# Eight weight slots instead of nine, an earlier load of the mixer's constants, and a subtraction moved to GpSimd, in a two-block transformer kernel

### What does this kernel compute?

```python
def first_block(x, c, ctx, c_ctx, w_mod, b_mod, g_norm1, g_norm2, w_in_even, ...):
    for i in range(DEPTH):                      # DEPTH = 2
        m_lat = adaln(c, w_mod[i], b_mod[i])
        h = modulate(x, g_norm1[i], m_lat[..., 0, :], m_lat[..., 1, :])
...
        if i % 2 == 0:
            y, yc = even_mixer(h, hc, ...)
        else:
            y = pool_mixer(h, w_in_odd[o], w_pool_grp[o], s_pool[o])
        x = x + m_lat[..., 2, :] * y
        h = modulate(x, g_norm2[i], m_lat[..., 3, :], m_lat[..., 4, :])
        x = x + m_lat[..., 5, :] * ec_moe(h, w_router[i], w_exp_gate[i], w_exp_up[i], w_exp_down[i])
    return rmsnorm(x, g_final)
```

### Which lines change?

- The ring has eight slots; the ninth is gone, and both expert stages and `w_in_odd` use one order of slots.
- XH and XL get memory of their own. The band and the group weights are put into that place, and ScalarE's queue loads all three constants of the pool mixer in the first expert stage, once the last rows are gathered; before, SyncE's queue loaded them after the two `w_in_odd` loads.
- ScalarE makes XH as soon as XN is there, ahead of the softmax exponential; GpSimd subtracts it to give XL, where VectorE did so after the choice of tokens.
- In `pe_rest` and `dve_rest` the gathered rows come ahead of the index and value columns.
- The router's constant (shift row times router) is summed by sixteen products on TensorE, where VectorE multiplied and reduced and one product added up the partitions.
- The final gain row is loaded ahead of the second expert stage; before, behind it.

```diff
--- before.py
+++ after.py
...
-        self.extra = self.M.n - 3 * SLOT
-        self.R = Ring([ring[:, i, :] for i in range(6)] + [self.M.at(f"ring{i}", self.M.n - i * SLOT, (SLOT,)) for i in (2, 1, 3)], self.E)
+        self.extra = self.M.n - 2 * SLOT
+        self.R = Ring([ring[:, i, :] for i in range(6)] + [self.M.at(f"ring{i}", self.extra + i * SLOT, (SLOT,)) for i in range(2)], self.E)
         self.ps = ctx.enter_context(nc.psum_tensor("ps", [128, 8, 512], F32))
...
         ps, free = S.B.take((1, 7), ("rconst",), ("mod_dve", "rconst"))
-        w.wait_ge(*(E.at(*f) for f in free), E.at("mod_dve", "shifted", 1))
-        e.matmul(ps[:, 0:32], S.ones, S.PR[:, 1, 0:32], start=True, stop=True, skip_group_check=True).then_inc(*E.up("mod_pe", "rconst"))
+        w.wait_ge(*(E.at(*f) for f in free), *E.end("routers"), E.at("mod_dve", "column", 23))
+        for i in range(2):
+            ins = mm(e, ps[:, 16 * i:16 * i + 16], [(S.colm[i][:, 24 + k, 0:1].broadcast_to([128, 128]), S.router[i][:, k, :]) for k in range(8)])
+        ins.then_inc(*E.up("mod_pe", "rconst"))
         yield
...
             yield
-        self.dve_shifted(v, w)
         for which in range(2):
...
-    def dve_shifted(self, v, w):
-        S, E = self.S, self.S.E
-        part = [S.PR[:, 0, 128 * i:128 * i + 128].rearrange("p (k e) -> p k e", k=8) for i in range(2)]
-        w.wait_ge(*E.end("routers"), E.last("mod_dve"), E.at("mod_pe", "turned", 23))
-        for i in range(2):
-            ins = v.tensor_tensor(part[i], S.router[i], S.colm[i][:, 24:32, 0:1].broadcast_to([128, 8, 16]), ALU.mult)
-        ins.then_inc(*E.up("mod_dve", "terms"))
-        w.wait_ge(E.at("mod_dve", "terms"))
-        for i in range(2):
-            v.tensor_reduce(S.PR[:, 1, 16 * i:16 * i + 16], part[i].rearrange("p k e -> p e k"), AX, ALU.add).then_inc(*E.up("mod_dve", "shifted", i))
...
-MOE = ("moe_pe", "moe_dve", "moe_act")
+MOE = ("moe_pe", "moe_dve", "moe_act", "moe_pool")
 class Moe:
-    SLOTS = (0, 3, 4, 5, 1, 2, 6, 7, 8), (4, 5, 1, 2, 6, 7, 0, 3, 8)
+    SLOTS = (0, 3, 4, 5, 1, 2, 6, 7)
...
         M.top = S.after_first
-        at_xs = M.top
         self.XS = M.take("XS", 8, 512)
-        self.CUR, self.MI = M.at("CUR", at_xs, (4, 256)), M.at("MI", at_xs + 1024, (16, 32))
-        self.REP = M.at("REP", at_xs + 7 * 512 + 128, (2, 128))
...
         self.HT = M.take("moe_HT", 8, 256)
-        self.XL, self.XH = M.at("XL", at_x, (2, D), F32R), M.at("XH", at_h, (2, D), F32R)
         self.GR = M.at("GR", at_x, (16, 256))
-        self.GX = S.gate[:, 0, :]
+        self.CUR, self.MI, self.REP = M.at("CUR", at_h, (4, 256)), M.at("MI", at_h + 1024, (16, 32)), M.at("REP", at_h + 1536, (2, 128))
+        self.GX = M.at("GX", at_x, (D,))
+        at_b = M.top
+        self.XH, self.XL = M.take("XH", 2, D, dt=F32R), M.take("XL", 2, D, dt=F32R)
         self.at_small = M.top
...
-        self.BD = M.at("band", S.extra, (4, 2, 256))
-        self.WG = M.at("w_group", S.extra + 2048, (4, 2, 256))
+        self.BD = M.at("band", at_b, (4, 2, 256))
+        self.WG = M.at("w_group", at_b + 2048, (4, 2, 256))
         self.SPG = S.gate[:, 0, :]
...
             ps, free = B.take((0, 1), ("rows", i, hf), (("moe_act", "moe_dve")[hf], "rows", i))
-            w.wait_ge(*(E.at(*f) for f in free), E.at("moe_dve", "pick", i, 0), E.at("moe_dve", "xl", i, 1))
+            w.wait_ge(*(E.at(*f) for f in free), E.at("moe_dve", "pick", i, 0), E.at("moe_pool", "xl", i, 1))
             mm(e, ps, [(self.PN[:, t, 0:128], x[:, t, 512 * hf:512 * hf + 512]) for t in range(2) for x in (self.XH, self.XL)]).then_inc(
...
         S, E, B, r = self.S, self.S.E, self.S.B, slice(0, 16)
+        for k in range(8):
+            ps, free = B.take((4, 5, 6, 7), ("xs", i, k), (self.by(k), "xs", i, k))
+            w.wait_ge(*(E.at(*f) for f in free), E.at("moe_dve", "pick", i, 1))
+            mm(e, ps[:, 0:384], [(every8(x[:, t, :], k), self.PN[:, t, 128:512]) for t in range(2) for x in (self.XH, self.XL)]).then_inc(
+                *E.up("moe_pe", "xs", i, k))
         for what in ("index", "value"):
...
             e.transpose(ps[:, 0:16], self.REP[r, int(what == "value"), :], S.ident[r, 0:16]).then_inc(*E.up("moe_pe", what, i))
-        for k in range(8):
-            ps, free = B.take((6, 7, 4, 5), ("xs", i, k), (self.by(k), "xs", i, k))
-            w.wait_ge(*(E.at(*f) for f in free), E.at("moe_dve", "pick", i, 1))
-            mm(e, ps[:, 0:384], [(every8(x[:, t, :], k), self.PN[:, t, 128:512]) for t in range(2) for x in (self.XH, self.XL)]).then_inc(
-                *E.up("moe_pe", "xs", i, k))
...
         self.dve_repeat(v, w, i, "value", self.VL)
-        for t in range(2):
-            self.dve_low(v, w, i, t)
         w.wait_ge(E.at("moe_pe", "tokens", i))
...
-    def dve_low(self, v, w, i, t):
-        E = self.S.E
-        w.wait_ge(E.at("moe_act", "xh", i, t))
-        v.tensor_tensor(self.XL[:, t, :], self.XN[:, t, :], self.XH[:, t, :].bitcast(F32), ALU.subtract).then_inc(*E.up("moe_dve", "xl", i, t))
...
         A, C = S.scale_of(i, 1), S.shift_of(i, 1)
+        for k in range(1, 8, 2):
+            w.wait_ge(E.at("moe_pe", "xs", i, k))
+            v.tensor_scalar(self.XS[:, k, 128:512], B.of("xs", i, k)[:, 0:384], A(k, 0), C(k, 0), ALU.mult, ALU.add).then_inc(*E.up("moe_dve", "xs", i, k))
         w.wait_ge(E.at("moe_pe", "index", i))
...
         v.tensor_copy(self.VCOL, B.of("value", i)[:, 0:16]).then_inc(*E.up("moe_dve", "value", i))
-        for k in range(1, 8, 2):
-            w.wait_ge(E.at("moe_pe", "xs", i, k))
-            v.tensor_scalar(self.XS[:, k, 128:512], B.of("xs", i, k)[:, 0:384], A(k, 0), C(k, 0), ALU.mult, ALU.add).then_inc(*E.up("moe_dve", "xs", i, k))
...
         a.activation(stat[:, 20:21], S.onecol, ACT.Exp).then_inc(*E.up("moe_act"))
+        for t in range(2):
+            w.wait_ge(E.at("moe_dve", "xn", i, t))
+            a.activation(self.XH[:, t, :], self.XN[:, t, :], ACT.Copy).then_inc(*E.up("moe_act", "xh", i, t))
         w.wait_ge(E.at("moe_dve", "max", i))
...
         ins.then_inc(*E.up("moe_act", "exp", i))
-        for t in range(2):
-            self.act_high(a, w, i, t)
         w.wait_ge(E.at("moe_pe", "rows", i, 0))
...
             a.activation(self.XS[:, k, 128:512], B.of("xs", i, k)[:, 0:384], ACT.Identity, scale=A(k, 0), bias=C(k, 0)).then_inc(*E.up("moe_act", "xs", i, k))
+        if i == 0:
+            w.wait_ge(E.at("moe_dve", "gr", 0), E.at("moe_pe", "xs", 0, 7))
+            I = S.I
+            a.dma_start(self.BD, I["k_band"].rearrange("p (a b c) -> p a b c", a=4, b=2)).then_inc(*E.up("pool_const", by=16))
+            a.dma_start(self.WG, I["w_pool_grp"][0].rearrange("g (k p) n -> p g k n", p=128)).then_inc(*E.up("pool_const", by=16))
+            a.dma_start(self.SPG, I["s_pool"][0:1, :].broadcast_to([128, D])).then_inc(*E.up("pool_const", by=16))
         for n in range(1, 16):
...
-    def act_high(self, a, w, i, t):
-        E = self.S.E
-        w.wait_ge(E.at("moe_dve", "xn", i, t), E.at("moe_pe", "logits", i))
-        a.activation(self.XH[:, t, :], self.XN[:, t, :], ACT.Copy).then_inc(*E.up("moe_act", "xh", i, t))
...
+    def pool(self, g, w, i):
+        E = self.S.E
+        for t in range(2):
+            w.wait_ge(E.at("moe_act", "xh", i, t))
+            g.tensor_tensor(self.XL[:, t, :], self.XN[:, t, :], self.XH[:, t, :].bitcast(F32), ALU.subtract).then_inc(*E.up("moe_pool", "xl", i, t))
...
     def sp(self, sp, w):
-        S, E, I, m = self.S, self.S.E, self.S.I, self.moe
         for half in range(2):
-            sp_columns(S, sp, w, Moe.SLOTS[1], ("odd", half), I["w_in_odd"][0], half * 512, 512)
-        _, before, _ = S.R.take((8,), ("pool",))
-        w.wait_ge(E.at("used", before), E.at("moe_pe", "first", 0, 1))
-        sp.dma_start(m.SPG, I["s_pool"][0:1, :].broadcast_to([128, D])).then_inc(*E.up("pool_const", by=16))
-        sp.dma_start(m.BD, I["k_band"].rearrange("p (a b c) -> p a b c", a=4, b=2)).then_inc(*E.up("pool_const", by=16))
-        sp.dma_start(m.WG, I["w_pool_grp"][0].rearrange("g (k p) n -> p g k n", p=128)).then_inc(*E.up("pool_const", by=16))
+            sp_columns(self.S, sp, w, Moe.SLOTS, ("odd", half), self.S.I["w_in_odd"][0], half * 512, 512)
...
                 ins.then_inc(*E.up("mix_pe", "map", t, g2))
-        E.alias("mix_pe", "used", ("pool",))
...
         S, E = self.S, self.S.E
-        w.wait_ge(E.at("moe_pe", "first", 1, 1))
+        w.wait_ge(E.at("mix_dve", "scaled", 3))
         a.dma_start(self.g, S.I["g_final"].rearrange("(a n) -> a n", a=1).broadcast_to([128, D])).then_inc(*E.up("g_final", by=16))
...
         self.mix.act(a, w)
+        self.norm.load(a, w)
         self.moe.act(a, w, 1)
-        self.norm.load(a, w)
...
         self.even.pool(g, w)
+        for i in range(2):
+            self.moe.pool(g, w, i)
         w.wait_ge(*E.end("fin_dve"))
```

(6 more changed lines are left out.)

### Where does the old version spend its time?

How to read it: one execution, slowest core, us unless ns; L and a number is a source line. 1 busy time by engine, 2 the same in 40 slices (tenths; PEclk the granted TensorE clock), 3 DMA queues, 4 the chain that set the end, 5 groups by cost and what they waited for, 6 DMA issues and landing times.

```text
span 2508.1 us, 36050 instructions
## 1 busy us (share of the span) xinstructions
PE 2096.1 (84%) x16276; PEld 1503.0 (60%) x16276; DVE 915.6 (37%) x1324; ACT 740.3 (30%) x1126; POOL 94.4 (4%) x136
## 2 busy tenths in 40 slices
PE   5997886666667876566659999989999999999999
PEld 3764542222223532222229989968988988878997
DVE  4655430000002410000025447566445444444533
ACT  4433310000001200000025446346445444354542
POOL 2100000000000000000000101000100100000110
PEclk9999988888889897878889999989999999999999
DMA  8369789999999599999994444306555555435552
GB/s 285 134 235 386 306 378 427 428 428 428 427 425 365 222 427 427 429 427 427 428 380 158 164 151 162 108 29 206 165 202 178 184 201 193 169 134 170 174 172 97
DMA packets 200025, 679.28 MB, mean 271 GB/s; under 512 B 7952, under 2 KB 101296, under 8 KB 175552
## 3 DMA queue, kind: packets, MB, share of 16 engines
q1 hardware_dynamic: 196656, 667.12, 68.2%
q0 software_dynamic: 2496, 7.24, 0.8%
q10 hardware_dynamic: 720, 2.62, 0.3%
HBM read 675.90 MB, written 1.05 MB: 270 GB/s over the span
## 4 chain that ended last, share of the span: by engine, by line
PE 56%; DMA 34%; DVE 5%; ACT 3%; SPq 1%; issue 1%; DVEq 0%; ACTq 0%
PE ps L253 45%; DMA ring<-in_w_exp_gate 14%; DMA ring<-in_w_exp_up 8%; DMA ring<-in_w_exp_down 7%; DMA ring<-in_w_mod 4%; PE ps L1869 2%; PE ps L2647 2%; DVE ring_r L679 1%; PE ps L782 1%; PE ps L611 1%; DMA ring<-in_ffn_wgu 1%; ACT ring_r L670 1%; SPq L698 1%; DMA w_group<-in_w_pool_grp 1%; PE ps L1884 1%
## 5 line engine op out<-in xcount | busy, mean ns | idle before, releaser
L253 PE MATMUL ps<-HH,ring_r 128*128 128x256 f32 x2720 | 538.5, 282 | 2.7 <-DVE ret_V L3470 2.2
L253 PEld LDWEIGHTS ps<-HH,ring_r 128*128 128x128 f32 x2720 | 436.4, 189 | 6.5 <-DVE ret_V L3470 2.7
L1869 PE MATMUL ps<-ring,XS 128*32 128x256 f32 x4096 | 297.1, 442 | 150.5 <-DMA ring<-in_w_exp_gate 108.7
L679 DVE TENSOR_TENSOR ring_r<-ring,ring_r 128x2048 fp32r<-128x2048 f32 (+2 forms) x150 | 320.8, 2178 | 193.8 <-ACT ring_r L670 193.8
L1869 PEld LDWEIGHTS ps<-ring,XS 128*32 128x32 f32 x4096 | 138.8, 124 | 335.3 <-DMA ring<-in_w_exp_gate 162.0
L253 PE MATMUL ps<-HL,ring_r 128*128 128x256 f32 x1136 | 319.5, 281 | 0.0
L670 ACT ACTIVATE ring_r<-ring 128x2048 fp32r<-128x2048 f32 (+2 forms) x152 | 269.2, 1821 | 123.0 <-PE ps L253 75.0
L1884 PE MATMUL ps<-ring,AT 128*32 128x512 f32 x960 | 158.6, 796 | 130.1 <-DMA ring<-in_w_exp_down 124.6
L2097 ACT ACTIVATE SG<-ps 128x256 f32<-128x256 f32 x32 | 12.3, 383 | 804.6 <-PE ps L1869 789.9
L253 PEld LDWEIGHTS ps<-HL,ring_r 128*128 128x128 f32 x1136 | 214.9, 189 | 0.4 <-issue 0.2
L1986 DVE TENSOR_TENSOR AA<-SG,ps 128x256 f32<-128x256 f32 x32 | 13.5, 421 | 514.1 <-PE ps L1869 514.1
(11 more groups left out here) (560 smaller groups left out, 2811.4 us busy)
## 6 DMA issues: line engine op xcount, KB each, us to landing
ring<-in_w_exp_gate SPq DMA_DIRECT2D x64, 2048.0 KB, 41.7
ring<-in_w_exp_up SPq DMA_DIRECT2D x64, 2048.0 KB, 40.7
ring<-in_w_exp_down SPq DMA_DIRECT2D x64, 2048.0 KB, 40.7
ring<-in_ffn_wgu SPq DMA_DIRECT2D x88, 1024.0 KB, 7.7
ring<-in_w_mod SPq DMA_DIRECT2D x24, 2048.0 KB, 13.9
ring<-in_ffn_wd SPq DMA_DIRECT2D x20, 2048.0 KB, 7.8
ring<-in_odd_w_in SPq DMA_DIRECT2D x12, 2048.0 KB, 7.8
ring<-in_even_w_in SPq DMA_DIRECT2D x6, 2048.0 KB, 8.3
```

The costliest lines, as they stand in the source:

```text
L253: ins = e.matmul(out, l, r, start=start and i == 0, stop=stop and i == n - 1, skip_group_check=True)
L679: v.tensor_tensor(lo[:, c], s[:, c], hi[:, c].bitcast(F32), ALU.subtract).then_inc(*E.up("split_dve", name, q))
L1869: ins = e.matmul(self.GU[which][32 * j:32 * j + 32, :], self.XS[:, 4 * hk + k, 32 * n:32 * n + 32], W[:, k, 256 * j:256 * j + 256], start= ...
```

### How long did it take before?

| | |
|---|---|
| median of 3 runs | 2509.86 us (2509.09 to 2510.32) |
| profiled execution | 2509.86 us, span 2508.1 us |
| mean granted TensorE clock | 0.927 |
| PE / DVE / ACT / POOL busy | 84% / 37% / 30% / 4% |
| DMA | 679.28 MB, mean 271 GB/s |
| chain that ended last | PE 56%, DMA 34%, DVE 5%, ACT 3% |
| `ring<-in_w_exp_gate`, `_up`, `_down` on the chain | 14%, 8%, 7% |
| `w_group<-in_w_pool_grp` on the chain | 1% |

### Did it help?

Change in run time: +0.61%.

| | median | ratio to the kernel before, 95% interval |
|---|---|---|
| before | 2509.48 us | |
| changed | 2523.10 us (2520.83 to 2524.08) | 1.0061 [1.0049, 1.0073] |
| changed, run again beside the last two experiments | 2523.69 us | 1.0054 [1.0041, 1.0067] |

What follows compares the result with a forecast made beforehand. The weight stream was taken as the bound, pausing only while a stage routes with full slots. 9.8 + 6.5 - 5.3 - 0.8 = +10.2 us, a little off for overlap: 2519.3 us, range 2513 to 2524.

Steps and rivals of the forecast that it cites:

- the lost slot: At both expert stages' restarts, one 2,048 KB load fewer is in with eight slots: 2 x 4.9 = +9.8 us.
- The constants: Loaded in the first expert stage's saturated stream, about +6.5 us; pool mixer products start sooner, -5.3 us.
- The step that failed: the even stage: Sixteen small products replace one in the even stage; may cost as much as the gain row saves, -0.5 us at most.
- overlap: A little taken off the sum of +10.2 us for the whole kernel, giving 2519.3 us.
- The subtraction on GpSimd: In both routings, 2.3 us leaves VectorE's chain, but picks also need the token product: 2 x -0.4 = -0.8 us.
- The gain row: The final gain row's load leaves the end of the second expert stage: -0.5 us at most.

Runs made afterwards that it cites:

- the last two experiments: The kernel before with the router's sum on TensorE alone, 2515.33 us; the changed kernel with the low part's subtraction back on VectorE, 2523.70 us.

### Why the prediction had the direction and missed the size

The forecast was slower by 9.4 us; measured were 15.3 us [12.3 to 18.3], so the forecast lies below the interval.

**Main cause of the outcome: the lost slot.** The forecast said that the kernel is bound by its weight stream, which pauses only while an expert stage routes with all slots full, and that a slot fewer costs one transfer at each of the two restarts, 9.8 us. With nothing changed but nine slots to eight, the kernel took 2521.53 us, a ratio of 1.0046 [1.0030, 1.0062] or +11.5 us [7.5 to 15.6], and the two expert stages grew by 5.1 and 4.9 us while the steady rate stayed at 427 GB/s. Right, and about three quarters of the loss. The Trainium skill states in "DMA: Bandwidth & Descriptors", section "Where 436 GB/s comes from", a ceiling of 435 GB/s for the ports into SBUF and about 358 GB/s for loads from HBM. The traces agree with the first, as the stream ran at 427 to 428 GB/s, and not with the second.

**The constants: right, and a little too dear.** The forecast set 6.5 us of stream against 5.3 us of wait in the mixer. Adding the early load to the kernel with eight slots moved the time by 0.6 us, within the intervals. In the traces the first expert stage took 6.5 us more and the way to the mixer's products 4.9 us less: the forecast had left out a 0.6 us instruction of VectorE that still stands between the normed columns and the products. Another 1.8 us, which the forecast did not have, came back because those products no longer began at the lower clock after a wait.

**The step that failed: the even stage.** The router's constant, which VectorE had multiplied and reduced, is summed by sixteen small products on TensorE in the changed kernel. The forecast gave them 0.5 us at most, set against the gain row's better place, and then took 0.8 us off the sum for overlap, which no run shows. Alone, the small products made the kernel before slower by 5.5 us [3.5 to 7.8] (ratio 1.0022 [1.0014, 1.0031]); undone in the changed kernel they gave 3.8 to 5.5 us back, by which of its two ratios is taken. This is most of what was missing. The forecast took its half microsecond from no row. The products load 128x128 float32 weights 32 times, 3.48 us in TensorE's row; only about 0.9 us of this falls into what had been a wait, and everything behind them comes 2.5 us later in every profile with them. Up to 3.3 us more were spent at TensorE's lower clock level in two of those four. The page "TensorE: Matmul & The Clock Gate" of the Trainium skill, section "LDWEIGHTS (loading the stationary operand)", says that a weight load's time goes by the columns of the stationary operand, and gives 107 ns for 128 of them. The trace agrees: the 32 loads of 128 columns began 109 ns apart at a granted clock of 1.00 (each record lasts 190 ns, so they overlap), though only 16 columns streamed behind each.

**The subtraction on GpSimd: hardly any gain, as forecast.** Of the 2.3 us that left VectorE's chain in each routing, the forecast let only 0.4 us count, since the token product ends as late. With the subtraction put back on VectorE the changed kernel took 2523.70 us against 2523.69, so the forecast's 0.8 us did not show in the time. The first routing lost its 0.4 us again: a product of 128x32 on VectorE took 0.71 us beside the GpSimd subtraction and 0.20 us without it. The Trainium skill, "SBUF — State Buffer", section "SBUF: two separate sides", has a VectorE instruction with two SBUF inputs and a GpSimd instruction that reads SBUF share a port pair, which the one that starts first holds for its whole instruction. The trace agrees: in all six traced routings of this kind the product ended 0.07 to 0.13 us after the first of the two subtractions, though it had begun from 0.1 to 0.6 us ahead of that end.

**The gain row.** From the first expert product of the second stage to the second block's first weights the four profiles with it moved (two of the changed kernel, one with the router's sum and one with the subtraction back on VectorE) took 447.9 to 448.1 us, and the two with eight slots and the old place 449.2: about 1.2 us won, the transfer of its 0.5 MB. The forecast had 0.5 us at most. No run moved this load alone. The other order of the gathered rows came with it in all four profiles; in the first expert stage, where the gain row plays no part, that order was worth at most 0.3 us (462.3 and 462.6 us with the subtraction or the router's sum back on VectorE, 462.6 us with eight slots and early constants in the old order).

The parts add up to 11.5 (slots) + 0.6 (constants) + 5.5 (small products) + 0 (subtraction) - 1.2 (gain row) = 16.4 us, against 15.3 measured; several of these terms are uncertain by 2 to 4 us, so the agreement proves little beyond the order of size. What stays open is whether the small products cause the falls of the clock behind them or whether those come by chance, and about 2 us in the second block, where each of the seven other profiles took 1.3 to 2.7 us longer than the one profile of before, with the same code.

### What carries over to other kernels?

Where a stream of loads is the limit and stands still only when all buffers are full, a buffer was worth about one transfer at each such stop (5.1 and 4.9 us here, for a transfer of 4.9 us) and nothing in between: count the stops before giving one up. Moving a load into a saturated stream costs its bytes; that is even only if a wait of the same size goes. Work moved from one engine to another is priced at what it takes there, less the waits it fills: for the small matrix products here that was their weight loads, not their columns.

### What did the runs show of the hardware?

- A float32 product of 128x128 by 16 columns took 0.22 us in a row of them (16 in 3.48 us; each has two weight loads, whose records last 190 ns and begin 109 ns apart), and one by 128 columns, in the gate rows just ahead, took 0.22 us as well (8 in 1.78 us). The granted clock was 1.00 in both.
- The stream kept 427 to 428 GB/s with eight slots as with nine. With a second queue beside the first it moved 423 GB/s (335 to 455 us, against 427 before), and a 1,024 KB load on that queue took 51.3 us to land.
- After a wait of 6.2 us the first three products of 512 columns took 2.93 us, at a granted clock of 0.50; after one of 1.3 us four took 1.99 us, at 1.00.
- A product of 128x32 on VectorE, 0.20 us alone, took 0.71 us when it began 0.6 us ahead of the end of a GpSimd subtraction, and ended with it.
